# Taking the last output-projection block by token tiles, with routing beside it and the expert loads reordered

## The diff under test

The last block is taken by token tiles: all eight slabs for tile 0, then for tile 1, and so on. The high and low parts of its first four slabs get space of their own in slot 3 of the ring (`late_hi`, `late_lo`), beside two of the four tiles of scaled rows. Transposes and logits of a tile are placed between the steps of later tiles, and VectorE routes a tile as soon as its logits are there, instead of all four together. SyncE asks for all slabs first, then for slots 1 and 2 of the ring; slot 3's gate weights after the block's last matmul, its up weights after the last store of scaled rows was asked for, its down weights after the stores have landed; slots 4 and 5 after the first gather has landed.

```diff
+LATE = NSTEP - ND
+END = LATE + NT * ND
...
+        late = ring + 3 * slot_size
+        late_hi = place("late_hi", [P, RAW, R], F32R, late)
+        late_lo = place("late_lo", [P, RAW, R], F32R, late + 8 * KiB)
+        hx = [place(f"hx{t}", [P, D], F32, offset)
+              for t, offset in enumerate((late + 16 * KiB, late + 20 * KiB, arena + 4 * KiB,
+                                          arena + 8 * KiB))]
...
-        beside += [(58 + t, ("xT", t, 0)) for t in range(NT)]
-        beside += [(NSTEP - 1, ("logits", t, 0)) for t in range(2)]
-        beside += [(NSTEP, ("xT", t, 1)) for t in range(2)]
-        beside += [(NSTEP, ("logits", 0, 1)), (NSTEP, ("xT", 2, 1)), (NSTEP, ("logits", 1, 1)),
-                   (NSTEP, ("xT", 3, 1))]
-        beside += [(NSTEP, ("logits", t, half)) for t in (2, 3) for half in range(2)]
-        beside += [(NSTEP, ("ranks",))]
+        beside += [(LATE + 4 + 2 * t, ("xT", t, 0)) for t in range(NT)]
+        beside += [(LATE + 9, ("logits", 0, 0)), (LATE + 11, ("xT", 0, 1)),
+                   (LATE + 13, ("logits", 1, 0)), (LATE + 15, ("logits", 0, 1)),
+                   (LATE + 18, ("xT", 1, 1)), (LATE + 20, ("logits", 2, 0)),
+                   (LATE + 22, ("logits", 1, 1)), (LATE + 26, ("xT", 2, 1)),
+                   (LATE + 28, ("logits", 3, 0)), (LATE + 29, ("logits", 2, 1)),
+                   (END, ("xT", 3, 1)), (END, ("logits", 3, 1)), (END, ("ranks",))]
...
-                if g == 57:
-
-                    aux.wait_read(sp, ("mT", NT - 2, 0))
-                    aux.wait_read(sp, ("mT", NT - 1, 0))
-                    gate(1, 1, s_wgu[0])
-                if g == 58:
-                    up(1, 1, s_wgu[0])
...
-            down(2, 2, s_wd[1])
-            gate_up(3, 3, s_wgu[1])
+            aux.wait_read(sp, ("mT", NT - 2, 0))
+            aux.wait_read(sp, ("mT", NT - 1, 0))
+            for slot in (1, 2):
+                gate_up(slot, slot, s_wgu[slot // 2])
+                down(slot, slot, s_wd[slot // 2])
+
+            def store_hx(t):
+                sp.wait_ge(s_hx, t + 1)
+                sp.dma_start(hx_rows[tokens(t), :], hx[t][:]).then_inc(s_hxout, 16)
+
+            for t in range(NT - 1):
+                store_hx(t)
+            main.wait_full(sp, (NB - 1, NT - 1))
+            gate(3, 3, s_wgu[1])
+            store_hx(NT - 1)
+            up(3, 3, s_wgu[1])
+
+            sp.wait_ge(s_hxout, 16 * NT)
             down(3, 3, s_wd[1])
 
-            main.wait_full(sp, (NB - 1, NT - 1))
+            sp.wait_ge(s_xs[0], 16)
             gate_up(4, 4, s_wgu[2])
             down(4, 4, s_wd[2])
-            for t in range(NT):
-                sp.wait_ge(s_hx, t + 1)
-                sp.dma_start(hx_rows[tokens(t), :], hx[:, t, :]).then_inc(s_hxout, 16)
-
-            sp.wait_ge(s_xs[0], 16)
 
             main.wait_full(sp, ("logits", NT - 1))
             gate_up(5, 5, s_wgu[2])
             down(5, 5, s_wd[2])
...
             for t in range(NT):
-                own(dve.max(gtop[:, t, :], glog[:, t, :]))
-            own.settle()
-            for t in range(NT):
-                own(dve.max_index(gidx[:, t, :], gtop[:, t, :], glog[:, t, :]))
...
+                residual(1, t)
+                if 0 < t < NT - 1:
+                    route(t - 1)
+                if t == NT - 1:
+                    route(NT - 2)
+                rstd(1, slice(t, t + 1), 1 + t + 1).then_inc(s_rstd, 1)
+            route(NT - 1)
...
-            for g in range(ND, NSTEP + 1):
+            for g in range(ND, LATE):
...
+            for turn in range(LATE, END + 1):
+                if turn < END:
+                    t, k = divmod(turn - LATE, ND)
+                    step(LATE + k, (t,))
+                while todo and todo[0][0] == turn:
+                    do(todo.pop(0)[1])
```

More of the change, by code:

```diff
@@ L282, in build @@
         xs = [place(f"xs{i}", [P, D], F32, arena + at_kib * KiB) for i, at_kib in enumerate((0, 20, 16))]
-        hx = place("hx", [P, NT, D], F32, arena + 4 * KiB)
         xsT = place("xsT", [P, ND, P], F32, arena + 4 * KiB)
@@ L597, in tokens, with raw_user @@
             return slice(t * P, (t + 1) * P)
+        def raw_user(g):
+            return None if g < ND else g - ND if g < ND + RAW else g - RAW
         def slot_user(g):
-            return None if g < ND else g - ND if g < ND + RAW else g - RAW
+            if LATE <= g < LATE + RAW:
+                return None
+            return g - ND if g >= LATE else raw_user(g)
         def w_raw_of(g):
@@ L606, in w_hi_of @@
         def w_hi_of(g):
+            if LATE <= g < LATE + RAW:
+                return late_hi[:, g - LATE, :]
             return first_hi[:, g - RAW, :] if RAW <= g < ND else w_hi[:, g % RAW, :]
         def w_lo_of(g):
+            if LATE <= g < LATE + RAW:
+                return late_lo[:, g - LATE, :]
             return first_lo[:, g - RAW, :] if RAW <= g < ND else w_lo[:, g % RAW, :]
@@ L646, in _ @@
             for g, (b, k) in enumerate(STEPS):
-                if slot_user(g) is not None:
-                    sp.wait_ge(s_whi, slot_user(g) + 1)
-                    sp.wait_ge(s_wlo, slot_user(g) + 1)
+                if raw_user(g) is not None:
+                    sp.wait_ge(s_whi, raw_user(g) + 1)
+                    sp.wait_ge(s_wlo, raw_user(g) + 1)
                 if b < NB_IN:
@@ L847, in _ @@
                         transposed_high("mT", mT_hi, t, 0)
-                if g == 61:
-                    act.wait_ge(s_cleared, 16 * 2 * ND)
-                    for t in range(NT):
[L851 to L858, removed]
+            act.activation(root_loaded[:], eps, ACT.Sqrt)
+            act.wait_ge(s_cleared, 16 * 2 * ND)
+            for t in range(NT):
+                main.wait_read(act, (NB - 2, t))
+                half_squares(t, 0)
                 read_aux(("xT", t, 0), xT[:, half_rows(0), tokens(t)])
@@ L867, in _ @@
                 deviation(1, slice(t, t + 1), half_ss[:, 1, t:t + 1], half_ss[:, 2, t:t + 1])
[L868 to L872, removed]
+                if t == 2:
+                    act.wait_ge(s_wlo, NSTEP)
+                if t == NT - 1:
+                    main.wait_full(act, (NB - 1, NT - 1))
+                act.wait_ge(s_rstd, t + 1)
+                act.activation(hx[t][:], x[:, t, :], ACT.Copy, scale=stat[:, 5, t:t + 1]
                                ).then_inc(s_hx, 1)
@@ L987, in _ @@
             own(pool.memset(xs[1][:], 0.0))
+            own(pool.memset(xs[2][:], 0.0))
             pool.wait_ge(s_gates, 1)
@@ L1022, in _ @@
             gather_pair(0, 1)
-            own(pool.memset(xs[2][:], 0.0))
-            own.settle()
             gather_pair(0, 2)
@@ L1188, in gate_tokens, with residual @@
                 ins.then_inc(aux.done(item), 1)
[L1190 to L1196, removed]
+            def residual(c, t):
+                item = (NB_IN + c, t)
+                main.wait_full(dve, item)
+                part = x[:, t, c * R:(c + 1) * R]
+                dve.tensor_tensor(part, main.bank(item)[:, :], part, ALU.add
+                                  ).then_inc(main.done(item), 1)
             for g in range(ND, NSTEP):
@@ L1250, in _ @@
                         transposed_low("mT", mT_hi, mT_lo, t, 0)
-                if g == 59:
-                    residual(0)
+            for t in range(NT):
+                residual(0, t)
             dve.wait_ge(s_hss, NT)
@@ L1256, in _, with route @@
                               ).then_inc(s_hbias, 1)
[L1257 to L1262, removed]
+            glog, elog = logit[:, :, NE:], logit[:, :, 0:NE].rearrange("p t (g e) -> p t g e", g=G)
+            def route(t):
                 main.wait_full(dve, ("logits", t))
+                dve.wait_ge(s_rstd, t + 1)
                 own(dve.scalar_tensor_tensor(logit[:, t, 0:NE + G],
@@ L1266, in _ @@
                                              brt[:], ALU.mult, ALU.add))
-            own.settle()
-            glog, elog = logit[:, :, NE:], logit[:, :, 0:NE].rearrange("p t (g e) -> p t g e", g=G)
-            for t in range(NT):
-                own(dve.max(gtop[:, t, :], glog[:, t, :]))
-            own.settle()
-            for t in range(NT):
-                own(dve.max_index(gidx[:, t, :], gtop[:, t, :], glog[:, t, :]))
-            own.settle()
-            own(dve.tensor_tensor(gsel[:], along(const[:, C_I32:C_I32 + G], NT),
-                                  spread(gidx[:, :, 0], G), ALU.is_equal))
@@ L1277, in _ @@
[L1277 to L1296, removed]
+                own.settle()
@@ new lines, in route @@
+                own(dve.max(gtop[:, t, :], glog[:, t, :]))
+                own.settle()
+                own(dve.max_index(gidx[:, t, :], gtop[:, t, :], glog[:, t, :]))
+                own.settle()
+                own(dve.tensor_tensor(gsel[:, t, :], const[:, C_I32:C_I32 + G],
+                                      gidx[:, t, 0:1].broadcast_to([P, G]), ALU.is_equal))
+                own.settle()
```

(34 more changed lines are left out.)

## What the kernel has to compute

```python
x = x + jnp.concatenate([ret, sgu], axis=-1) @ w_out[l]          # the output projection
t = rmsnorm(x, norm_ffn_gain[l]).reshape(T, D)
group_logits = t @ w_rg + b_rg
gsel = one_hot(argmax(group_logits), G)
exp_logits = einsum('td,gde->tge', t, w_re) + b_re
top_v, top_i = lax.top_k(sum(exp_logits * gsel[:, :, None], axis=1), TOP_K)
...
for g in range(G):
    a = einsum('td,edf->tef', t, w_gate_up[g])
    b = einsum('td,edf->tef', t, w_up[g])
    act = silu(a) * b * gates[:, g, :, None]
    y = y + einsum('tef,efd->td', act, w_down[g])
return rmsnorm(x + y, final_norm_gain)
```

## Baseline

| what | value |
|---|---|
| median of 3 runs | 518.68 us (517.41 to 520.35) |
| the profiled execution, its own time | 521.34 us |
| its span in the profile | 519.5 us |
| PE busy | 451.1 us, 87% |
| DVE, ACT, POOL busy | 46%, 28%, 16% |
| HBM read, written | 134.04 MB, 14.68 MB |

### Profiler output for the unedited kernel

How to read it: one execution, slowest core, us unless ns; L and a number is a source line. 1 busy time by engine, 2 the same in 40 slices (tenths; PEclk the granted TensorE clock), 3 DMA queues, 4 the chain that set the end, 5 groups by cost and what they waited for, 6 DMA issues and landing times.

```text
span 519.5 us, 6524 instructions
## 1 busy us (share of the span) xinstructions
PE 451.1 (87%) x2246; PEld 284.2 (55%) x2246; DVE 237.9 (46%) x617; ACT 143.7 (28%) x244; POOL 81.8 (16%) x82
## 2 busy tenths in 40 slices
PE   4899999999999699992789999999999998787821
PEld 3688888888888588892333334433433433233320
DVE  3736838347845744127243245336434622011196
ACT  3464336344262532654001110111111010111014
POOL 1403535002500300011111020110110011100000
PEclk9899999999999899995579999999999999899975
DMA  8523398622122139954779999999999999997624
GB/s 312 176 67 98 101 375 266 204 89 62 62 81 81 40 112 399 380 219 187 285 303 375 413 422 417 417 419 419 419 417 420 421 419 420 417 419 291 237 95 162
DMA packets 33402, 141.80 MB, mean 273 GB/s; under 512 B 5809, under 2 KB 6081, under 8 KB 21088
## 3 DMA queue, kind: packets, MB, share of 16 engines
q1 hardware_dynamic: 28224, 132.13, 64.5%
q0 software_dynamic: 4720, 9.14, 5.1%
q10 hardware_dynamic: 432, 0.19, 0.1%
HBM read 134.04 MB, written 14.68 MB: 286 GB/s over the span
## 4 chain that ended last, share of the span: by engine, by line
PE 74%; SPq 8%; DVE 8%; DMA 7%; issue 2%; ACT 1%; DVEq 0%; POOLq 0%; ACTq 0%
PE ps_bank L1713 17%; PE ps_bank L1662 11%; PE ps_bank L1664 11%; PE ps_bank L1663 11%; PE ps_bank L1741 8%; DMA sb_wgu<-in_w_expert_up 5%; SPq L637 3%; PE ps_bank L1724 3%; PE ps_bank L1546 3%; PE ps_bank L1706 3%; SPq L644 2%; SPq L634 2%; PE ps_bank L1557 2%; PE ps_bank L1628 2%; DVE sb_x L1456 1%
## 5 line engine op out<-in xcount | busy, mean ns | idle before, releaser
L1713 PE MATMUL ps_bank<-sb_wgu,sb_xsT 128*64 128x512 f32 x512 | 123.4, 622 | 10.0 <-DMA sb_wgu<-in_w_expert_up 9.1
L1713 PEld LDWEIGHTS ps_bank<-sb_wgu,sb_xsT 128*64 128x64 f32 x512 | 38.7, 142 | 77.2 <-issue 76.9
L1662 PE MATMUL ps_bank<-sb_w_hi,sb_hT_hi 128*128 128x512 f32 x176 | 71.7, 407 | 2.2 <-DVE sb_w_lo L1072 2.2
L1664 PE MATMUL ps_bank<-sb_w_hi,sb_hT_lo 128*128 128x512 f32 x176 | 69.7, 396 | 0.0
L1663 PE MATMUL ps_bank<-sb_w_lo,sb_hT_hi 128*128 128x512 f32 x176 | 69.6, 396 | 0.0
L1741 PE MATMUL ps_bank<-sb_wd,sb_actT 128*64 128x512 f32 x256 | 60.3, 613 | 9.0 <-DVE sb_actT L1417 5.1
L1072 DVE SCALAR_TENSOR_TENSOR sb_w_lo<-sb_w_raw,sb_gmix,sb_w_hi 128x512 fp32r<-128x512 f32 x44 | 38.2, 887 | 50.8 <-ACT sb_w_hi L770 50.7
L1411 DVE TENSOR_TENSOR sb_acts<-sb_silu_g,ps_bank 128x256 f32<-128x256 f32 x16 | 6.7, 421 | 117.4 <-ACT sb_silu_g L883 117.4
L770 ACT ACTIVATE sb_w_hi<-sb_w_raw,sb_gmix 128x512 fp32r<-128x512 f32 x44 | 31.4, 721 | 64.4 <-PE ps_bank L1664 38.5
L883 ACT ACTIVATE sb_silu_g<-ps_bank 128x256 f32<-128x256 f32 x16 | 6.2, 385 | 143.0 <-PE ps_bank L1713 143.0
L1007 POOL DMA_INDIRECT sb_xs<-hx_rows,sb_row_of x16 | 16.3, 1018 | 160.3 <-DVE sb_row_of L1347 141.8
(11 more groups left out here) (194 smaller groups left out, 584.8 us busy)
## 6 DMA issues: line engine op xcount, KB each, us to landing
sb_wgu<-in_w_expert_gate_up SPq DMA_DIRECT2D x32, 1024.0 KB, 16.1
sb_wgu<-in_w_expert_up SPq DMA_DIRECT2D x32, 1024.0 KB, 18.9
sb_wd<-in_w_expert_down SPq DMA_DIRECT2D x32, 1024.0 KB, 21.3
sb_w_raw<-in_w_in SPq DMA_DIRECT2D x44, 256.0 KB, 3.1
y_rows<-sb_wide SPq DMA_DIRECT2D x16, 256.0 KB, 4.1
sb_w_raw<-in_w_out SPq DMA_DIRECT2D x16, 256.0 KB, 2.7
sb_y_in<-y_rows SPq DMA_DIRECT2D x8, 512.0 KB, 7.2
sb_x<-in_x SPq DMA_DIRECT2D x4, 512.0 KB, 6.0
```

What stands on the lines that cost most here:

```text
L1662: pe.matmul(dst, high[:, k, tokens(t)], w_hi_of(g), start=first, stop=False)
L1664: ins = pe.matmul(dst, low[:, k, tokens(t)], w_hi_of(g), start=False, stop=last)
L1713: ins = pe.matmul(gate_up_bank[half, :], xsT[:, k, half], wgu[slot][:, :, k, :], start=(k == 0), stop=(k == ND - 1))
```

## On the chip

Slower: a run takes 0.58% more time than it did.

The changed kernel takes 521.76 us (median of 20 runs, 519.88 to 524.84), the kernel before on the same chips 518.8 us (20 runs, 517.41 to 522.32). The ratio is 1.0058, with a 95% interval of 1.004 to 1.0076: slower by 3.0 us, where 1.3 us faster than 518.8 was forecast.

A forecast was written before the change was run, and what follows sets the result against it. Weight traffic was taken to set the expert stage's end. Minus 1.6 (earlier gather), plus 7.5 (moved expert), minus 7.3 (room), plus 0.3 (gaps) gave about -1.1, or 517.6 us; it predicted 517.5 us, range 513.5 to 521.0.

The forecast's parts named there:

- the room behind the gather: DMA from 249.7 to 300 us: moved 358 GB/s, short of 419 by 3.07 MB; filling it counted as minus 7.3 us.
- The stage is bound by the weight stream.: Expert stage: DMA engines full at 419 GB/s from 300 to 460 us, so weight traffic sets the end.
- the 27.70 us of the weight load on the chain: End of the chain: a weight load said to be awaited for 27.70 us.
- The block ends about 7.3 us later, and the picks come 1.6 us earlier.: Last output-projection block ends at 232.7 us instead of 225.4; picks at 238.4 instead of 240.0, first gather 1.6 us earlier.
- Plus 7.5 us for the moved expert: Start of the expert stage: one expert's 3.15 MB of weights moves behind the gather, costing 7.5 us at 419 GB/s.
- plus 0.3 us for gaps that stay: DMA stretch after the first gather: gaps left unfilled with two experts queued at the gather, costing 0.3 us.
- The strongest way to the other side,: After the gather: queued gathers and sends delay refills, expert costs half of 7.5 us or more, 522 us; slower chance 0.15.

## Looking back

### Why the prediction was wrong: the room behind the gather was counted as if all of it could be filled

The forecast was 517.5 us, the kernel takes 521.8 against 518.8. The main cause is one expert's weights (3.15 MB, 7.5 us at 419 GB/s) that must now be asked for behind the first gather, in a stage that the weight stream bounds. In the kernel before, moving only the fifth slot's request behind the gather cost 3.3 us (1.0063, interval 1.0031 to 1.0094). Leaving one expert's weights out of the changed kernel, so that as many bytes as before are asked for behind the gather, turned 1.0051 into 0.9963 of the kernel before (521.26 to 517.56 us).

Events of different executions are compared below from one early matmul of the output projection, the first with the low part of the activations, called the mark; its own place in the trace varies by up to 2.7 us.

1. *The stage is bound by the weight stream.* Right. From 300 to 460 us the DMA engines move 419 GB/s in both kernels. Delaying slot 3's loads to the end of the block, in the kernel before, moved the gather's landing by 6.9 us and the time by 7.0 (1.34% of 519.86). One reading beside it was wrong: the 27.70 us of the weight load on the chain are the time from its request to its landing, and TensorE waited only 2.83 us for it.

```profile
478.94 8.78 PE L1713 MATMUL ps_bank<-sb_wgu,sb_xsT 128*64 128x512 f32 x32 [2.83 <-DMA sb_wgu<-in_w_expert_up]
```

2. *The block ends about 7.3 us later, and the picks come 1.6 us earlier.* Nearly right. Counted from the mark, the block's last matmul begins at 54.8 us where it was 47.1, 7.7 us later. The last pick comes 5.9 us after the block's end where 5.7 were forecast. Together that leaves 1.0 us; the first gather is asked for 1.0 and 1.2 us earlier in two traces of the changed kernel. VectorE routes one tile in 2.5 us, and all four together took 4.3: the last two tiles in turn cost more than the four at once.

3. *Plus 7.5 us for the moved expert, minus 7.3 us of room, plus 0.3 us for gaps that stay.* This is the step that failed, and in it the term of 0.3 us. The room was there: 6.7 and 7.3 us in two traces of the kernel before. But in the 50.3 us after the gather the changed kernel moved 399 and 406 GB/s in two traces, and the kernel before with the fifth slot's request behind the gather moved 402, where 419 would be full. So 1.6 to 2.4 us stay empty, not 0.3. All of it lies in the first 10 us behind the gather. The request waits for the landing, so nothing of it can be in the queue at once: in one trace the first 2.5 us move 202 GB/s, half of full, and lose 1.3 us, the next 7.5 us move 356 and lose 1.1; in the other they move 239 and 390 and lose 1.1 and 0.5.

```profile
246.00:248.50 2.50, 1.97 (x8) 1.57 (x8) 1.17 (x2) 0.00 (x0) 0.00 (x0) 0.50 0.69 202
248.50:256.00 7.50, 7.18 (x20) 2.39 (x22) 1.69 (x10) 0.00 (x0) 0.00 (x0) 0.59 0.98 356
```

The trace of the kernel before has the same thin stretch, as the sixth slot waits for the gather there too: 207 and then 369 GB/s, 2.2 us of its 7.3 us of room. More bytes asked for at the same moment did not fill that part.

```profile
249.70:252.20 2.50, 1.97 (x8) 1.57 (x8) 1.15 (x2) 0.00 (x0) 0.00 (x0) 0.50 0.71 207
252.20:259.70 7.50, 7.17 (x24) 2.52 (x26) 1.70 (x10) 0.00 (x0) 0.00 (x0) 0.66 0.90 369
```

With the fifth slot asked for ahead of the gather in the changed kernel, the first 2.5 us behind the landing moved 392 GB/s.

The Trainium skill, page "DMA: Bandwidth & Descriptors", section "Latency and other measured facts", puts the fixed cost of a DMA at about 2 us; the thin stretch behind the request here is of that order, and no run measured a single transfer's share of it.

With 2.0 us in place of 0.3, 7.0 of room and 1.1 for the gather, the sum is 7.5 - 7.0 + 2.0 - 1.1 = +1.4 us. The bytes moved agree: 1.2 us behind by 122 us after the mark. The time is 3.0 us longer. So of the 4.1 us between the forecast's -1.1 and the measured +3.0, the gaps are 1.7, the gather 0.5, the room 0.3, and about 1.6 us lie in no term of the sum.

4. *What the rest is.* Found in part. The read-back of the experts' rows, which opens the tail, is asked for 2.55 us later on the mean of two traces each, and the weights of pair 13 (pairs counted from 0 to 15) land 2.6 us later already: 269.0 and 268.7 us after the mark before, 272.2 and 270.7 in the changed kernel. In bytes the stream is only about half as much behind. The other half shows at the weights that TensorE waits for: when pair 14's had landed, SyncE's queue had moved 96.62 and 96.66 MB since the mark in the kernel before, and 97.27 and 97.12 MB in the changed one. So some 0.55 MB, 1.3 us at 419 GB/s, had been moved there beyond what the kernel before had moved at the same pair; up to the read-back all four moved 101.72 MB. Why is open. With only the fifth slot's request moved, the kernel before had 96.37 MB at that point, so this half does not come with the moved request as such. Whether some of the 16 DMA engines lag behind the others was not measured.

```profile
q1 hardware_dynamic: 14410, 96.62, 82.6%
```

```profile
q1 hardware_dynamic: 14499, 97.27, 82.7%
```

The first row is the kernel before from 178.10 to 463.37 us (packets, MB, share), the second the changed kernel from 175.40 to 463.84 us. A TensorE at half clock is not the rest: in one trace of the changed kernel pair 14 took 9.95 us for 7.09, the clock granted at 0.50 in its first 4 us, but its weights had come late before that; and the kernel before has such stretches at pair 13 (8.78 and 10.09 us).

5. *The strongest way to the other side,* that the gap is not filled and the expert costs half its price or more, at 522 us: that is what happened, within 0.3 us. Its cause was named as gathers and sends that queue behind the weights and delay the first refills. That is not what the trace shows: the first refill is asked for 12.8 us after the gather's landing (258.79 against 246.0), nearly as before (261.97 against 249.7, 12.3 us).

The range ended at 521.0, 0.8 us short. It was drawn around a median of three runs and one trace of 521.34 us that was not typical; the two traces of a kernel stood up to 2.7 us apart before the changed part began.

### What to carry to other kernels

In a stage that a stream of loads bounds, count the bytes that can only be asked for after the stage's first dependency, and credit idle stretches behind it only where requests are already in the queue when they begin. Scratch space taken from a prefetch ring is paid in such bytes: here the request of one slot of six, moved behind the gather, cost 3.3 us by itself, and the 1.1 us won on the path to the gather did not pay for it. Pulling the request ahead of the dependency was no way out here, where both share the engines: the gather then took 8.61 us in place of 4.43, and the kernel 523.22 us. And compare two traces from an event in front of the change, not from the start of the span.

### What the runs showed of the hardware that was not expected

In two runs a small transfer that shares the engines with weights was held up by weights asked for ahead of it. The stores of the scaled rows (4 x 512 KB) landed 4.1 us after their request in the kernel before (the median of four), with 3.15 MB asked for ahead of them. With slot 3's loads moved to the end of the block, 6.3 MB stood ahead of them: the median was 12.3 us, and the last store took 14.05 us, 9 to 11 us after the weights had been asked for. The first gather went from 4.43 us in the changed kernel to 8.61 us with 3.15 MB more asked for 2 to 3 us ahead.

Executions of one program differ by 5 us (517.4 to 522.3), and part of that arises in the dense part: the first matmul of the output projection with the low part of the activations stood at 176.0 and at 178.1 us in two executions of the kernel before, at 175.4 and 178.1 us in two of the changed one.
